# Twelve constant 128x128 products on TensorE ahead of the first projection of a normed input, at five call sites

**Profiler page.** The page is one execution under the profiler, slowest core; times in us unless marked ns, Lnnn a source line. Parts: engine busy times, 40 slices in busy tenths (PEclk is TensorE's granted clock), DMA queues, the critical chain, the costliest instruction groups (busy, mean ns, idle before and its releaser), DMA issues.

```text
span 3510.0 us, 56323 instructions
## 1 busy us (share of the span) xinstructions
PE 3348.9 (95%) x23414; PEld 3099.7 (88%) x23414; DVE 2119.9 (60%) x3180; ACT 1776.6 (51%) x2702; POOL 636.4 (18%) x260
## 2 busy tenths in 40 slices
PE   5889999999999889999999999999999999999899
PEld 5878999997888769999988887979989988899899
DVE  6755956656776556946645556575645455755453
ACT  4524556664444545556654555445445444544462
POOL 0000886660000003976630000000000000000000
PEclk7979999999999999999999999999999999999999
DMA  6343554447887333554455654423434732244255
GB/s 237 126 151 105 166 180 140 142 150 262 277 276 249 126 120 127 181 163 139 142 171 194 198 191 154 148 97 124 176 115 163 191 121 100 94 161 167 105 184 133
DMA packets 262450, 565.59 MB, mean 161 GB/s; under 512 B 15343, under 2 KB 91443, under 8 KB 261427
## 3 DMA queue, kind: packets, MB, share of 16 engines
q1 hardware_dynamic: 262196, 561.99, 48.3%
HBM read 560.89 MB, written 1.05 MB: 160 GB/s over the span
## 4 chain that ended last, share of the span: by engine, by line
PE 84%; DVE 7%; ACT 3%; DMA 2%; POOL 2%; issue 1%; SPq 0%; DVEq 0%; ACTq 0%
PE ps L372 9%; PE ps L374 9%; PE ps L373 9%; PE ps L1813 7%; PE ps L1814 7%; PE ps L1815 7%; PE ps L1896 7%; PE ps L1898 7%; PE ps L1897 7%; PE ps L1861 3%; POOL uvr_split L2206 2%; DVE ring_split L445 2%; DMA big<-mod_w 1%; PE ps L502 1%; PE ps L541 1%
## 5 line engine op out<-in xcount | busy, mean ns | idle before, releaser
L2206 POOL TENSOR_TENSOR uvr_split<-uvr,high_split 128x1024 fp32r<-128x1024 f32 x172 | 432.0, 2515 | 1081.5 <-ACT high_split L1943 1081.5
L1815 PE MATMUL ps<-consts_sb_split,uvr_split 128*128 128x256 f32 x2048 | 579.1, 283 | 0.0
L1943 ACT ACTIVATE high_split<-uvr 128x1024 fp32r<-128x1024 f32 x342 | 360.9, 1056 | 239.7 <-PE ps L1898 195.8
L374 PE MATMUL ps<-uvr_split,ring_split 128*128 128x256 f32 x1680 | 476.7, 284 | 0.0
L1814 PE MATMUL ps<-ht_split,high_split 128*128 128x256 f32 x1488 | 424.0, 285 | 0.0
L445 DVE TENSOR_TENSOR ring_split<-big,high_split 128x2048 fp32r<-128x2048 f32 x111 | 251.7, 2268 | 266.5 <-ACT high_split L437 265.6
L445 DVE TENSOR_TENSOR ring_split<-big,hot_split 128x2048 fp32r<-128x2048 f32 (+2 forms) x111 | 248.6, 2239 | 267.7 <-ACT hot_split L437 266.4
L1813 PE MATMUL ps<-consts_sb_split,high_split 128*128 128x256 f32 x1392 | 403.5, 290 | 6.8 <-DVE ht_split L577 3.8
L1897 PE MATMUL ps<-uvr_split,hot_split 128*128 128x512 f32 x1024 | 401.2, 392 | 0.0
L1815 PEld LDWEIGHTS ps<-consts_sb_split,uvr_split 128*128 128x128 f32 x2048 | 392.0, 191 | 0.0
L488 ACT ACTIVATE big<-ps 128x512 f32<-128x512 f32 (+1 forms) x226 | 132.3, 585 | 400.8 <-PE ps L374 237.5
(11 more groups left out here) (449 smaller groups left out, 8635.2 us busy)
## 6 DMA issues: line engine op xcount, KB each, us to landing
uvr<-peer_uv SPq DMA_DIRECT2D x512, 512.0 KB, 3.7
big<-mlp_w SPq DMA_DIRECT2D x32, 2048.0 KB
big<-w_in SPq DMA_DIRECT2D x26, 2048.0 KB
uvr<-mod_w SPq DMA_DIRECT2D x56, 512.0 KB, 6.4
big<-peer_w_q SPq DMA_DIRECT2D x8, 2048.0 KB
big<-hy_w_in SPq DMA_DIRECT2D x7, 2048.0 KB
big<-mod_w SPq DMA_DIRECT2D x24, 512.0 KB, 4.1
big<-mod_w SPq DMA_DIRECT2D x4, 2048.0 KB
```

Of the source, the lines that this page charges most:

```text
L374: m = mm(out, wl, x_high[:, k, :], start=False, stop=en)
L1815: return mm(out, w_low, x_high, start=False, stop=stop, **kw)
L1943: SE.activation(expert_high(e), expert(e), ACT.Copy).then_inc(S["expert_high"], 1)
L2206: GE.tensor_tensor(expert_low(j), expert(j), expert_high(j).bitcast(F32), ALU.subtract)\
```

**Starting point.**

| what | value |
|---|---|
| median of three runs | 3515.15 us (3512.21 to 3515.73) |
| the profiled execution | 3511.83 us, its span 3510.0 us |
| PE busy | 3348.9 us, 95% of the span |
| DVE, ACT, POOL busy | 60%, 51%, 18% |
| mean granted TensorE clock | 0.979 of full |
| moved from HBM | 560.89 MB, 160 GB/s over the span |

**Computes.**

```python
# first model, layer 0 (hybrid mixer) and 1 (latent attention)
h = rmsnorm(x, norm_mix[layer]) * (1.0 + sc1) + sh1
cq, ckv, k_rope = jnp.split(h @ w_in, ...)            # layer 1: "mla_ckv" comes first
x = x + g1 * y
h = rmsnorm(x, norm_ffn[layer]) * (1.0 + sc2) + sh2
q = (h @ w_q)                                         # "peer_q", then 16384 experts
x = x + g2 * peer_ffn(h, ...)
# second model, each layer
hn = rmsnorm_2(h, ln_mix[i]); aq, ak, ... = split_cols(hn @ w_in[i], IN_SPLITS)   # "att_q"
h = h + mixed @ w_out[i]
h = h + memory_cross_attention(rmsnorm_2(h, ln_x[i]), ...)                        # "x_q"
hn = rmsnorm_2(h, ln_mlp[i])
h = h + jnp.square(jax.nn.relu(hn @ mlp_w1[i])) @ mlp_w2[i]                       # "mlp1"
```

**Change tried.** A constant `BUSY = 12` and a function are new: twelve float32 products of the 128x128 identity with a 128x128 matrix of ones, each overwriting the first 128 columns of the bank that was just acquired. They wait for nothing of their own. They stand in `split_steps` behind the wait for the weight piece and the acquisition of the bank, ahead of the wait for the first chunk pair. The first of `three_passes` then starts the same bank anew, so the products are not read.

```diff
+BUSY = 12
+        def keep_busy(b):
+            for _ in range(BUSY):
+                mm(ps[:, b, 0:P], C["ident"], C["ones"], start=True, stop=True)
...
-        def split_steps(name, x_high, x_low, kc, ncols, pool, reader, first=None):
+        def split_steps(name, x_high, x_low, kc, ncols, pool, reader, first=None, busy=False):
...
                     if first and c == 0 and list(w_low.shape[1:]) == [DC, 2 * P]:
                         b = acquire(pool)
+                        if busy:
+                            keep_busy(b)
                         for k in range(DC):
                             if k % 2 == 0:
                                 TE.wait_ge(S[first], S.nth(TE, first))
```

More of the change, by code:

```diff
@@ L1603, in mla_pe @@
             block_norm_pe(z.sq)
-            split_linear("mla_ckv", z.h_high, h_low, DC, 256, "act", "projections", first="x_split")
+            split_linear("mla_ckv", z.h_high, h_low, DC, 256, "act", "projections", first="x_split", busy=True)
             wide_q = split_steps("mla_cq", z.h_high, h_low, DC, 512, "act", "projections")
@@ L1825, in peer_pe @@
             block_norm_pe(z.sq)
-            split_linear("peer_q", parts_of(h_high), h_low, DC, HP * P, "act", "peer_q_in", first="x_split")
+            split_linear("peer_q", parts_of(h_high), h_low, DC, HP * P, "act", "peer_q_in", first="x_split", busy=True)
             i_, w = next_weight("sub_keys")
@@ L2500, in mixer_linears @@
             x_high, x_low = z.h_high, h_low
-            yield from split_steps("att_q", x_high, x_low, DC, 512, "act", "projections", first="x_split")
+            yield from split_steps("att_q", x_high, x_low, DC, 512, "act", "projections", first="x_split", busy=True)
             yield from split_steps("att_k", x_high, x_low, DC, 256, "act", "projections")
@@ L2996, in cross_pe @@
             next(values_of)
-            split_linear("x_q", z.h_high, h_low, DC, D, "act", "xq_in", first="x_split")
+            split_linear("x_q", z.h_high, h_low, DC, D, "act", "xq_in", first="x_split", busy=True)
             next(values_of)
@@ L3110, in mlp_pe @@
             block_norm_pe(z.sq)
-            split_linear("mlp1", z.h_high, h_low, DC, D_FF, "act", "relu_out", first="x_split")
+            split_linear("mlp1", z.h_high, h_low, DC, D_FF, "act", "relu_out", first="x_split", busy=True)
             out = split_steps("mlp2", z.act_high, z.act_low, D_FF // P, D, "dve", "residual_in", first="act_split")
```

**Estimate beforehand.** It took TensorE to bound the kernel (PE busy 95% of the span). Added length +11.0 and gain −1.4 made +9.6 us: 3524.8 from the median 3515.15, taken as 3524, range 3517 to 3529.

**Outcome.** About level: a run takes 0.29% more time than it did.

The changed kernel takes 3525.65 us (median, 3523.98 to 3531.7, 8 runs) against 3515.44 us (8 runs): ratio 1.0029, 95% interval 1.0019 to 1.0039, or +10.2 us where +9.6 was worked out. The profiled execution took 3524.64 us, span 3522.8 against 3510.0.

The account below looks back on a forecast made before the run.

Parts of the forecast that it names:

- The four places without a wait: Ahead of att_q and x_q, in both layers, the products are pure length: 3 x 2.7 + 2.9 = 11.0 us.
- The term of `att_q` layer 1: There the products lie in the slow part, 4.35 us, and the passes get 1.5 us back: 2.9 us net.
- The products' price: Each group of 12 products, priced from the key scores' row at 0.222 us a product, takes 2.7 us.
- The five waiting places: At peer 0 and 1, latent attention, MLP 0 and 1: products cost nothing, clock stays full, gain 1.4 us.
- rival A: The clock pays in full at the five waiting places: −8.5 us there, +2.5 in all, 3517.7 us; chance 0.10.
- DVE's split of the second piece is the limit: At the waiting places DVE's low part (L445, 2.29 us) sets when the second piece starts, leaving 0.75, 0.42, 0.22 us at three.
- It passes through: Behind att_q and x_q TensorE's later waits (1.15, 2.84, 3.48 us) don't shrink, so all the added length counts.
- Rival C: The products don't hold the clock at the waiting places: no gain, +11.0 us, 3526, up to 3529; chance 0.11.

Follow-up runs that it names:

- e2: Against the kernel before: the twelve products ahead of att_q and x_q alone, none at the five waiting places; 3527.75 us, ratio 1.0028.
- e1: Against the kernel before: the twelve products at the five waiting places alone, none ahead of att_q and x_q; 3514.0 us, ratio 0.9992.
- e5: As e1, with 18 products instead of 12 at the five waiting places; ratio 1.0002 to the kernel before.
- e3: As e1, and ACT writes the second weight piece's high part ahead of the norm's logarithm; 3505.36 us, ratio 0.9971 to the kernel before.
- e4: The kernel before with the reorder of e3 but without any products; ratio 0.9997.
- e6: As e1, but each product moves one column instead of 128; ratio 1.0002 to the kernel before.
- e8: The kernel of e3 again, on another chip; 3510.41 us, ratio 0.9985 to the kernel before.
- e7: e3 and three more groups of twelve products, at latent attention and in cross-attention of both layers; 3508.05 us, ratio 0.9978 to the kernel before.

**Why the prediction was right.**

The size and the mechanism both held, place by place. That the time came within 0.6 us of the sum is partly luck: the spans of the two traces are 12.8 us apart, and the clock elsewhere moves single executions by more than that 0.6.

- *The four places without a wait: +11.0.* e2 has +10.8 in its stretches and +9.8 (6.0 to 13.7) in its time. 2.7 us held for the three groups at full clock (2.66 to 2.68). The term of `att_q` layer 1, 2.9 us, was 2.8 in e2, but in the trace after the products ran wholly at half clock (5.12 us, PEclk 0.50) and got back only 1.45 us from the passes: 3.7 us. The single-column sums ahead of them, slow in part, took 4.25 us there instead of 3.48, another 0.8 us. That term depends on when the clock falls, and should have had 2.7 to 4.5 us as its bounds. The prediction has the clock fall during those sums; in the trace before they ran at PEclk 1.00 to their end at 2863.18, and the fall came 0.5 us into the passes.
- *The products' price.* The key scores' row was the right one: 0.22 us a product.
- *The five waiting places: no cost, clock at full, −1.4.* Place by place −0.76, 0, 0, −0.41 and −0.20 us in the trace after, against −0.75, 0, 0, −0.42, −0.22 predicted. e1's time agrees (it rules out rival A, not a gain of nothing), e5 confirms it by moving the first pass without moving the second piece, and e3 by moving DVE's split and with it TensorE.
- *DVE's split of the second piece is the limit.* Shown by e3 against e1 and e4. What I had not seen is how small a step removes it: ahead of the logarithm ACT was idle for 1.80 us at peer 0, 2.11 at MLP 0 and 1.30 at latent attention, and the high part takes 1.9. Only at latent attention did that delay the logarithm (0.55 us). With DVE's split out of the way the first piece took 6.53 us at the three places of the first model, not 5.84. At peer 0 about 0.5 us of that are waits on the input's pairs (the passes of each of the first two pairs take 1.71 us, not 1.46), which the prediction priced at 0.3 us under rival A; the rest is DVE's split once more, which ends 0.06 us ahead of the second piece.
- *It passes through.* The three waits of the earlier trace rows kept their length to 0.1 us in the trace after, and none shrank in e2; one of TensorE's waits for a weight split grew (1.29 to 2.46 us in the mixer of layer 0).
- *Rival A* (the clock pays in full) would have been −8.5 us in e1; −1.4 was measured at the places, and no more than −5.6 fits its time. The Trainium skill's rule ("TensorE: Matmul & The Clock Gate", part "HAM oscillation") puts the penalty at half of the slow time; the five first pieces before were slow for about 18 us by their PEclk, so it would give about 9 us, an estimate by that page, and these places don't agree with it. Half the slow time is the price where TensorE's own pace sets the end, as in the cross-attention stage (25.36 against 23.68 us at PEclk 0.93: 3.4 us slow, 1.7 lost); here it wasn't. *Rival C* in its plain form fell with PEclk 1.00 in all five; its cause is real for single-column products (e6).

Why e3 gained more (10 us) than its places and e8 less (5 us) shows in the granted clock of every execution. In both, those at 0.978 took 3514 to 3516 us and those at 0.983 to 0.984 took 3499 to 3502 us: the same kernel at the same clock takes the same time on both chips, and e3 had more executions with a high clock (6 of 12 at 0.982 or more, against 3 of 12 in e8). What stays open is where in the kernel those 15 us lie, since no execution with the high clock was traced, and why the share differs.

**What to carry to other kernels.**

Filling a wait of TensorE with products kept its clock at all five places here and cost nothing (at a sixth, in e7, the clock fell all the same), but it pays only if TensorE is what sets the end of the stretch behind it; look first for the next semaphore that it will wait for, and move that one too. A filler placed by a shared helper also lands where there is no wait, and there it costs its whole length: 10.8 us here against a gain of 1.4. Where a stage has a slow clock in one trace, look at the same stage in other traces before pricing it.

**What was not expected of the hardware.**

Float32 products of one column, back to back at 0.11 us a record, filled the waits and let the clock fall to half at all five places (PEclk 0.65 to 0.79), while products of 128 columns at the same pace held it at 1.00. The single-column sums ahead of `att_q` sometimes behaved alike: the clock fell during them in layer 1 of the trace after (PEclk 0.81 from 2863.66 to 2867.91), but not in layer 0 of it.

The cost of a slow clock came in steps. The same cross-attention stage took 23.68 us at PEclk 1.00, about 25.3 at 0.93 and 26.6 at 0.87, in different executions and even in two layers of one, so a stage's time can differ by 3 us with no change in the kernel.
